# Rounded halves for the adaLN sums, constant products in four joints, and other banks for two first groups

## What was changed

The last adaLN step stays in PSUM; VectorE then copies the sum rounded to fp32r (`ada_hi`) and subtracts to get the rest (`ada_lo`), and TensorE sums both with fp32r matmuls. `aff` moves into the convolution's own tiles. The sums in `ffn_out` and in one `products_y` stand later in TensorE's order. In the four folded joints TensorE issues constant products of `ident` and `dist` (2, 2 and 1) into banks of the transposed halves ahead of its waits. In two stages the first group goes into banks 4 and 6, and the wait for the normalised tiles stands behind it.

```diff
...
-ADA_OUTS = (5, 11, 17)
+ADA_OUTS = (7, 12, 17)
...
+HELD = (2, 2, 1)
...
-        ada_part = sb("ada_part", [P, 2, GW])
-        aff = sb("aff", [P, 2, 2, SEQ])
+        ada_hi = sb("ada_hi", [P, 2, GW], F32R)
+        ada_lo = sb("ada_lo", [P, 2, GW], F32R)
         pick = sb("pick", [P, 2, 2])
+        pick_r = sb("pick_r", [P, 2, 2], F32R)
...
-        bch, u_pad, conv_y = stage_tiles("conv", ("bch", [P, T, 3 * D], F32), ("u_pad", [P, 2, 2, SEQ + 2], F32),
-                                   ("conv_y", [P, 2, SEQ], F32))
+        bch, u_pad, conv_y, aff = stage_tiles("conv", ("bch", [P, T, 3 * D], F32), ("u_pad", [P, 2, 2, SEQ + 2], F32),
+                                        ("conv_y", [P, 2, SEQ], F32), ("aff", [P, 2, 2, SEQ], F32))
...
+        def first_out(aside, t, lo, hi):
+
+            return ps[:, (TURN, OUT)[t] if aside else 2 * t, lo:hi]
...
-                do("ffn_in", f"ffn_w_in_2{i}0", ada=i == 0)
+                do("ffn_in", f"ffn_w_in_2{i}0", ada=i == 0, aside=i == 0)
...
-                    do("products", "na_w_kv", 4, GW, "kv_n", then=dict(src="z", folded=1))
+                    do("products", "na_w_kv", 4, GW, "kv_n", then=dict(src="z", folded=1), aside=True)
...
                 split(4)
+                silu(0, lambda g, t, lo, hi: first_out(aside, t, lo, hi))
...
                     for g in (0, 1):
-                        silu(g)
                         split(4)
                         split_hid(g, bass.ds(i * 4 + 2 * g, 2))
-                silu(FG - 1)
+                        silu(g + 1)
...
-                dve.memset(pick[:, 1, 1:2], 1.0).then_inc(*my.up("taken", 2))
+                step(dve.memset(pick[:, 1, 1:2], 1.0))
+                dve.tensor_copy(pick_r[:, :, :], pick[:, :, :]).then_inc(*my.up("taken", 2))
...
+                        got = first_out(aside, t, 0, width) if g == 0 else group_out(g, t, 0, width)
+                        ins_ = dve.tensor_copy(product_columns(dst, g, width)[:, t, :], got)
...
-                gate(0)
+                gate(0, lambda g, t, lo, hi: first_out(aside, t, lo, hi))
+                if aside:
+                    dve.wait_ge(*my.last())
...
-                    if k == KC - 1 and g > 0:
-                        dve.wait_ge(sems["ada_mm"], my.at("ada_mm", n["ada_mm"]))
                     w = ada_land[:, k // 2, (k % 2) * GW:(k % 2 + 1) * GW]
                     for who in range(both):
                         acc = ps[:, ADA_ACC + who, :]
-                        to = ada_part[:, who, :] if k == KC - 1 else acc
                         c = ccol[:, k, who:who + 1]
                         if k == 0:
-                            ins_ = dve.tensor_scalar(to, w, c, None, ALU.mult)
+                            ins_ = dve.tensor_scalar(acc, w, c, None, ALU.mult)
                         else:
                             dve.wait_ge(sems["ada_steps"], my.at("ada_steps", n["ada_steps"] - both + 1))
-                            ins_ = dve.scalar_tensor_tensor(to, w, c, acc, ALU.mult, ALU.add)
+                            ins_ = dve.scalar_tensor_tensor(acc, w, c, acc, ALU.mult, ALU.add)
                         ins_.then_inc(*my.up("ada_steps"))
+                if g > 0:
+                    dve.wait_ge(sems["ada_mm"], my.at("ada_mm", n["ada_mm"]))
+                dve.wait_ge(*my.last())
+                for who in range(both):
+                    ins_ = dve.tensor_copy(ada_hi[:, who, :], ps[:, ADA_ACC + who, :])
+                step(ins_)
+                for who in range(both):
+                    ins_ = dve.tensor_tensor(ada_lo[:, who, :], ps[:, ADA_ACC + who, :], ada_hi[:, who, :].bitcast(F32), ALU.subtract)
+                ins_.then_inc(*my.up("ada_split"))
...
+            def hold(b, count):
+
+                for _ in range(count):
+                    pe.matmul(bank(b), ident[:, :], dist[:, :, :].rearrange("p t s -> p (t s)"), start=True, stop=True)
...
+                by_turns = bool(later)
                 for t in range(T):
-                    if fresh:
+                    if fresh and not aside:
                         name, value = free[t]
+                        if name == "normed_v" and by_turns:
+                            hold((OUT, TURN)[t], HELD[1 + t])
                         pe.wait_ge(sems[name], my.at(name, value))
...
+            def first_group(width, aside):
+
+                group_by_tile((TURN, OUT) if aside else (0, 2), width, fresh=True, aside=aside)
+                if aside:
+                    for t in range(T):
+                        name, value = free[t]
+                        pe.wait_ge(sems[name], my.at(name, value))
...
+                first_group(width, aside)
                 group((1, 3), width)
...
-                    after[1] = ada_sum
+                    after[2] = ada_sum
...
-                group_by_tile((0, 2), GW, fresh=True)
+            def ffn_in(w, rms=False, ada=False, aside=False):
+                first_group(GW, aside)
                 turn_free()
...
+                if folded is not None and not now:
+                    hold(TURN, HELD[0])
...
-                pe.wait_ge(sems["ada_steps"], my.next("ada_steps", KC * both))
+                pe.wait_ge(sems["ada_split"], my.next("ada_split"))
                 if g > 0:
                     pe.wait_ge(sems["ada_sum"], my.at("ada_sum", n["ada_sum"]))
                 for who in range(both):
-                    done = pe.matmul(ps[0:2, ADA_OUT, :], pick[:, who, :], ada_part[:, who, :], start=(who == 0), stop=(who == both - 1))
+                    pe.matmul(ps[0:2, ADA_OUT, :], pick_r[:, who, :], ada_hi[:, who, :], start=(who == 0), stop=False)
+                    done = pe.matmul(ps[0:2, ADA_OUT, :], pick_r[:, who, :], ada_lo[:, who, :], start=False, stop=(who == both - 1))
...
```

More of the change, by code:

```diff
@@ L341, in build @@
             "ada_steps",
+            "ada_split",
             "ada_mm",
@@ L638, in ada_extra, with products @@
                 return {at: (lambda steps=steps: [step() for step in steps]) for at, steps in extra.items()}
-            def products(w, groups, width, dst, then=None):
+            def products(w, groups, width, dst, then=None, aside=False):
                 first = 8 if w == "na_w_kv" else 0
@@ L655, in products_y @@
                 stream(w, 0, 8, extra, rolled=False)
-            def ffn_in(w, rms=False, ada=False):
+            def ffn_in(w, rms=False, ada=False, aside=False):
                 if not ada:
@@ L972, in products_y, with ffn_in, silu @@
                     split(3 - done)
-            def ffn_in(w, rms=False, ada=False):
+            def ffn_in(w, rms=False, ada=False, aside=False):
                 if rms:
                     act.wait_ge(sems["rstd"], my.at("rstd", n["rstd"]))
-                def silu(g):
+                def silu(g, out=group_out):
                     act.wait_ge(sems["w_used"], my.next("w_used", 4))
@@ L983, in silu @@
                     for t in range(T):
-                        done = act.activation(sg[:, t, :], group_out(g, t, 0, 256), ACT.Silu,
+                        done = act.activation(sg[:, t, :], out(g, t, 0, 256), ACT.Silu,
                                               scale=stat[:, R_X + t:R_X + t + 1] if rms else 1.0)
@@ L1456, in products @@
                     for t in range(T):
-                        ins_ = dve.tensor_copy(product_columns(dst, g, width)[:, t, :], group_out(g, t, 0, width))
+                        got = first_out(aside, t, 0, width) if g == 0 else group_out(g, t, 0, width)
+                        ins_ = dve.tensor_copy(product_columns(dst, g, width)[:, t, :], got)
                     ins_.then_inc(*my.up("taken"))
@@ L1532, in products_y, with ffn_in, gate @@
                     ada_rows_out()
-            def ffn_in(w, rms=False, ada=False):
+            def ffn_in(w, rms=False, ada=False, aside=False):
                 if rms:
                     dve.wait_ge(*my.last())
-                def gate(g):
+                def gate(g, out=group_out):
                     dve.wait_ge(sems["silu_ready"], my.next("silu_ready"))
@@ L1542, in gate @@
                     for t in range(T):
-                        got = group_out(g, t, 256, 512)
+                        got = out(g, t, 256, 512)
                         if rms:
@@ L1549, in gate @@
                     ins_.then_inc(*my.up("taken"))
-                gate(0)
+                gate(0, lambda g, t, lo, hi: first_out(aside, t, lo, hi))
+                if aside:
+                    dve.wait_ge(*my.last())
                 times = (FG - 1) // 2
                 both = ada_vectors(ada_at[0])
-                sums = dict(ada_steps=KC * both, ada_mm=1, ada_sum=1, ada_bias_in=16 * both, ada_stored=16,
+                sums = dict(ada_steps=KC * both, ada_split=1, dve=1, ada_mm=1, ada_sum=1, ada_bias_in=16 * both, ada_stored=16,
                             **{f"ada_in{j}": 16 for j in range(4)}) if ada else {}
@@ L1977, in group, with group_by_tile @@
```

(13 more changed lines are left out.)

## What the kernel has to compute

```python
m = (s_c @ ada_w[i] + ada_b[i]).reshape(B, N_MOD, 1, D)      # s_c = silu(c)
mc = (s_cc @ ada_w[i] + ada_b[i]).reshape(N_MOD, D)          # s_cc = silu(c_ctx)

def half_step_ffn(x, shift, scale, gate, w_in, w_out, g, b):
    y = swiglu_ffn(modulate(x, shift, scale), w_in, w_out)   # (silu(a) * u) @ w_out
    return post_norm_update(x, y, gate, 0.5, g, b)

def post_norm_update(x, y, gate, res_w, g, b):
    return layer_norm(DN_ALPHA * x + res_w * gate * y, g, b)
```

## Where the time went without the edit

| what | value |
|---|---|
| profiled execution / its span | 2349.92 us / 2348.1 us |
| busy: TensorE, GpSimd, ScalarE, VectorE | 2182.0, 1700.3, 1093.7, 920.3 us |
| TensorE's granted clock, mean | 0.973 |
| float32 sums over the partitions (L2502) | 92 instructions, median 592 ns |
| TensorE waits, largest: for h_lo from VectorE (L1415), for w_lo from GpSimd (L757), for z from ScalarE (L1144, before the transposes of L2251), for ada_part from VectorE | 40.5, 32.8, 8.9, 5.9 us |
| 25 us from 1600, 1800, 2000, 2125 us (four joints): TensorE busy, granted clock | 18.38, 18.38, 18.39, 18.53 us; 0.80, 0.80, 0.83, 0.80 |
| 25 us from 1175, 1375 us (two joints without transposes): TensorE busy, granted clock | 21.58, 22.06 us; 1.00, 0.93 |
| DMA share in the 25 us from 1325 us (an `ffn_out` with adaLN loads) | 1.01 |

### Its profile

The page is one execution under the profiler, slowest core; times in us unless marked ns, Lnnn a source line. Parts: engine busy times, 40 slices in busy tenths (PEclk is TensorE's granted clock), DMA queues, the critical chain, the costliest instruction groups (busy, mean ns, idle before and its releaser), DMA issues.

```text
span 2348.1 us, 32246 instructions
## 1 busy us (share of the span) xinstructions
PE 2182.0 (93%) x10151; PEld 1750.7 (75%) x10151; DVE 920.3 (39%) x1795; ACT 1093.7 (47%) x1671; POOL 1700.3 (72%) x1367
## 2 busy tenths in 40 slices
PE   6998899999998999899999999998998999878996
PEld 5787777678877777677777777886887788666885
DVE  5555555543554443433443334354112210443112
ACT  4564355345654553444454354555544444434442
POOL 5646378777554786798788779726987989667985
PEclk9999999999999999999999999999999999989998
DMA  6435376655343778686777765524665566454663
GB/s 206 138 114 179 103 264 243 240 179 169 109 156 115 271 246 274 212 292 235 282 261 266 280 203 153 169 73 127 196 204 164 170 182 213 133 162 133 191 204 107
DMA packets 135701, 447.08 MB, mean 190 GB/s; under 512 B 22506, under 2 KB 28098, under 8 KB 135608
## 3 DMA queue, kind: packets, MB, share of 16 engines
q1 hardware_dynamic: 128920, 426.62, 55.0%
q10 hardware_dynamic: 6688, 19.23, 2.5%
HBM read 444.60 MB, written 3.03 MB: 191 GB/s over the span
## 4 chain that ended last, share of the span: by engine, by line
POOL 48%; issue 31%; PE 18%; DVE 1%; POOLq 1%; ACT 0%; DMA 0%; SPq 0%; ACTq 0%; DVEq 0%
POOL w_lo L757 47%; PE ps L1958 5%; PE ps L1960 5%; PE ps L1959 5%; PE ps L2401 1%; PE ps L2389 1%; PE ps L2366 1%; PE ps L2220 1%; POOLq L180 0%; PE ps L2362 0%; POOL ada_land L803 0%; POOLq L755 0%; PE ps L2332 0%; PE ps L2139 0%; PE ps L2334 0%
## 5 line engine op out<-in xcount | busy, mean ns | idle before, releaser
L757 POOL TENSOR_TENSOR w_lo<-land,w_hi 128x512 fp32r<-128x512 f32 x1308 | 1664.2, 1305 | 587.8 <-ACT w_hi L849 586.9
L849 ACT ACTIVATE w_hi<-land 128x1024 fp32r<-128x1024 f32 x654 | 691.6, 1060 | 959.3 <-PE ps L1960 746.7
L1958 PE MATMUL ps<-w_hi,h_hi 128*128 128x512 f32 (+1 forms) x1872 | 755.3, 403 | 70.0 <-DVE h_lo L1415 40.5
L1960 PE MATMUL ps<-w_hi,h_lo 128*128 128x512 f32 (+1 forms) x1872 | 738.9, 395 | 0.0
L1959 PE MATMUL ps<-w_lo,h_hi 128*128 128x512 f32 (+1 forms) x1872 | 738.4, 394 | 0.0
L1958 PEld LDWEIGHTS ps<-w_hi,h_hi 128*128 128x128 f32 x1872 | 357.9, 191 | 178.2 <-issue 57.6
L1960 PEld LDWEIGHTS ps<-w_hi,h_lo 128*128 128x128 f32 x1872 | 357.4, 191 | 77.0
L1959 PEld LDWEIGHTS ps<-w_lo,h_hi 128*128 128x128 f32 x1872 | 358.6, 192 | 69.6
L1438 DVE TENSOR_TENSOR hid_lo<-ps,hid_hi 128x512 f32 (+1 forms) x77 | 53.2, 691 | 609.3 <-ACT hid_hi L990 609.3
L1958 PE MATMUL ps<-w_hi,hid_hi 128*128 128x512 f32 x616 | 246.4, 400 | 12.3 <-POOL w_lo L757 12.2
L1960 PE MATMUL ps<-w_hi,hid_lo 128*128 128x512 f32 x616 | 242.2, 393 | 0.0
(11 more groups left out here) (259 smaller groups left out, 1883.6 us busy)
## 6 DMA issues: line engine op xcount, KB each, us to landing
land<-ffn_w_in_dram SPq DMA_DIRECT2D x220, 512.0 KB, 3.6
ada_land<-ada_w_dram SPq DMA_DIRECT2D x144, 512.0 KB, 5.1
land<-ffn_w_out_dram SPq DMA_DIRECT2D x110, 512.0 KB, 4.1
land<-w_ffn_in_dram SPq DMA_DIRECT2D x88, 512.0 KB, 3.7
land<-w_ffn_out_dram SPq DMA_DIRECT2D x44, 512.0 KB, 4.5
land<-na_w_qkv_dram SPq DMA_DIRECT2D x40, 512.0 KB, 4.2
land<-w_xkv_dram SPq DMA_DIRECT2D x32, 512.0 KB, 3.5
land<-w_in_dram SPq DMA_DIRECT2D x32, 488.0 KB, 3.4
```

The source lines that it names most:

```text
L757: done = pool.tensor_tensor(w_lo[:, slot, half], land[:, slot, half], w_hi[:, slot, half].bitcast(F32), ALU.subtract)
L849: act.activation(w_hi[:, slot, :], land[:, slot, :], ACT.Copy).then_inc(*my.up("hi_ready"))
L1958: pe.matmul(dst, lh, wh, start=first, stop=False)
L1960: done = pe.matmul(dst, ll, wh, start=False, stop=last)
```

## A guess before measuring

TensorE sets the pace in most stages with adaLN sums; GpSimd and DMA rings come close only after joints and where loads meet second halves. Gain 17 + 4 + 12 + 1 - 6 = 28 us: 2317 us, range 2303 to 2332.

## Timing with the edit

Change in run time: -1.2%.

The changed kernel takes 2320.23 us, the median of four runs from 2314.60 to 2325.17; the kernel before took 2347.29 us in the same comparison (2341.53 to 2352.90). The ratio is 0.9881 with a 95% interval from 0.9860 to 0.9902: 27.1 us faster. The profiled execution of the changed kernel took 2314.6 us, 5.6 us under its median, and that of the kernel before 2349.92 us, 2.6 us above its own; so the two traces differ by 35 us, of which some 8 us are scatter between executions.

What follows compares the result with a forecast made beforehand.

Steps and rivals of the forecast that it cites:

- adaLN sums as rounded halves: Sums on TensorE: four instructions per pair at 0.23 us instead of 0.45; at most 20 us, 17 us counted.
- VectorE's extra work: A copy and a subtraction more per vector, about 0.7 us each, hidden in loops, exposed beside query products: 6 us lost.
- the 0.22 us counted for it: Saving per sum instruction on TensorE, 92 of them: at most 92 x 0.22 = 20 us.
- The moved sums: First sum of a second half two blocks later: removes one VectorE wait of 4.2 us; 4 us in the sum.
- The constant products: Two, about 1.8 us, fit each joint wait and avoid half clock; four joints could give 17 us, 12 counted.
- the 22 slow products: At a joint, about 14 matmuls and later 8 run every 0.43 us instead of 0.23: 22 x 0.2 = 4.4 us.
- The other banks: The wait of 2.9 us goes, but GpSimd's end at 1186.39 sets the group's fourth unit: about 1 us.
- The rival: Four second halves starve TensorE by 6 us each; constant products run at half clock, overrunning their waits: 2350 us.

## Review

### Why the prediction came out, and where its steps missed

The time was forecast at 2317 us and came out at 2320.23, 28 us of gain against 27.1. The direction and the main cause were right, but that the sum came out so close was luck: several of its terms were wrong and cancelled.

**Main cause: the adaLN sums as rounded halves.** The forecast counted 17 us for them, less 6 us for VectorE's extra work, 11 us in all. Putting the float32 sums back into the changed kernel, and nothing else, brought 2337.73 us, 0.9951 of the kernel before instead of 0.9881: 16.4 us. A pair of sums holds TensorE for 1.00 us instead of 1.81, and in the four loops of the feed-forwards' first halves, where TensorE hardly waits, all of it reaches the end: 17.3 us there by the traces, of which 1.6 us are a stretch at half clock and no sum. Only 50 of the 92 instructions stand in these loops, so each saved more than the 0.22 us counted for it: the sum's first instruction also starts 0.35 us behind the start of the transposes ahead of it instead of 0.53, and the product behind the sum is followed by the next after 0.24 us instead of 0.34.

**VectorE's extra work, counted at 6 us, was mostly hidden.** In the loops TensorE never waits for it. Beside the first query products of the cross attention TensorE's wait for the sums rose from 1.0 to 3.7 us; that stage took 56.00 us before and 58.21 us after, but 55.98 us in the kernel with 32 more unused bytes, with the same wait of 3.7 us, so what the wait cost lies between nothing and 2.2 us. The cross attention's query and output products as a whole stayed level (162.33 and 162.16 us).

**The moved sums, counted at 4 us, were worth some 10.** With the sums of the second halves back at their old places the kernel took 2330.43 us (0.9925), 10.3 us more. Two things were missed. Behind the wait of 4.2 us the kernel before also ran at half clock: its four sums took 3.57 us instead of 1.88. And rounded halves are ready later: at the old places TensorE's waits for them add up to 17.9 us, with one of 6.83 us, while in the changed kernel they are 4.9 us. The move pays with either kind of sum: the first of the second halves took 76.50 us in the kernel before, 72.30 us with the sums moved and in float32, 77.56 us with rounded halves at the old places and 71.72 us with both. So in that stage it is also what lets the rounded halves pay, and the two differences, 16.4 and 10.3 us, are not independent of each other.

**The constant products, counted at 12 us, were worth less by most measures.** These are products of constants that TensorE issues in the waits at four joints behind a layer norm. The mechanism was right: without them the granted clock in the 25 us around the first joint is 0.80 and with them 1.00, and products behind the joint start 0.23 us apart instead of 0.43. But behind the joints TensorE then meets GpSimd's units earlier and waits for them (2.1 us instead of 0.9 at the first), and the 22 slow products counted for each joint were 16 to 19 in the kernel before. The four stages together became 10.4 us shorter from the kernel before to the changed one, and taking the constant products out made them 8.2 us longer. That kernel took 2326.83 us, a ratio of 0.9901 whose interval (0.9878 to 0.9924) overlaps that of the changed kernel; the difference is 4.7 us, and the time alone excludes neither nothing nor 12 us. The Trainium skill, "TensorE: Matmul & The Clock Gate", section "Wait — 56ns, not 53.3ns?", gives 426.7 ns from start to start for 512 columns at 1.2 GHz; the starts in the joints agree with 0.43 us. For 2.4 GHz it gives 215.7 ns, and here the traces show 0.227 to 0.233 us, so the measurement decides.

**The other banks brought nothing that can be seen, where 1 us was counted.** Here the first group of two stages goes into banks that are free earlier, so that TensorE need not wait for the layer norm. That GpSimd would set the end of that group was right: in the first of these stages its units end at 1165.52, TensorE starts the last one at 1165.58, and the 2.9 us of waiting only changed their name. Without the other banks the kernel took 2320.27 us, and the stages around them 196.90 and 116.87 us instead of 197.11 and 116.95.

**Missed altogether: the address.** The new 16-byte tile `pick_r` takes 32 bytes and moved all stage tiles, among them the hidden activations that TensorE loads as weights in the second halves, from 175168 to 175200. Their matmuls went from 0.2289 to 0.2333 us each. The kernel before with nothing but 32 unused bytes took 2357.82 us, 1.0034 of its time (1.0018 to 1.0049): some 8 us that the change gave away. 32 more bytes in the changed kernel brought 2308.9 us (0.9827). The forecast looked at what the new tiles hold, not at what they push.

**The sum of what the runs show**, by differences of ratios: 16.4 (rounded halves, VectorE's work in it) + 10.3 (moved sums) + 4.7 (constant products) + 0 (other banks) - 8 (address) = 23 us, against 27.1 measured. Each term is uncertain by 4 to 9 us, and each was taken with the other parts in place, so they need not add up; the agreement is no more than rough. Against the forecast, 16 us were counted too much (constant products 7, other banks 1, address 8) and 12 us too little (moved sums 6, rounded halves with VectorE's work 5 to 6).

**The rival** was that the later sums and the denser adaLN loads would starve TensorE in the four second halves by 6 us each, while the constant products would run at half clock and overrun their waits, which gave 2350 us. The constant products ran at full clock, two in 1.88 us, and left 0.42 and 0.82 us of the waits over. Starving shows in one place: in the second of these stages a wait for GpSimd's w_lo of 6.2 us instead of 4.5. But with the DMA at a share of 0.98 against 1.00 the loads are no denser there, and the stage's 80.16 us became 80.99 where the kernel before with 32 unused bytes, without any of the change, takes 81.15. With the float32 sums at the new places that wait is 7.7 us, so the copies and subtractions are not what lengthens it. The other three stages gained, so it did not carry the outcome.

### What to carry to other kernels

A small reduction on TensorE in float32 was worth splitting into rounded halves where TensorE is busy throughout, but the split makes its operand late: move the consumer back at the same time, and look in the trace for half clock behind a wait, instead of counting the wait by its length alone. When a wait is taken away, look up which engine's units the next group needs and when they end; the wait may only change its name. After adding a small tile, compare the pace of untouched stages in both traces, and try other alignments of the big operand tiles; here the old one was not the best. When terms of a sum are read from runs that each undo one part, keep their uncertainty beside them before calling a close total an explanation.

### What the hardware showed that was not expected

TensorE's pace depends on the address of the tiles that moved together, among them the one it loads as weights. With hid_hi at 175200 (a multiple of 32 only) a matmul of 512 columns started every 0.2333 us, at 175168 (a multiple of 64) every 0.2289 us, and at 175232 (a multiple of 128) every 0.2267 us, each over 144 matmuls of the last second half at full clock. The addresses follow from the sizes of the tiles ahead; the traces show the pace alone. The slowest pace stands in both kernels at the same address, the other two in one kernel each. hid_lo and the other stage tiles moved by the same 32 bytes, so which tile sets the pace was not told apart, and what in the chip causes it stays open.

A wait does not always cost clock. Behind a wait of 2.2 us for GpSimd near the start of the first loop TensorE ran at half clock for some 3.4 us in the trace with the float32 sums put back (granted clock 0.65 from 300.6 to 305.5 us) and at full clock in that of the changed kernel (1.00 from 306.2 to 311.0 us). So two traces can differ there by 1.6 us that no edit explains.
